# Expert weights in twenty places of 1 MB instead of ten of 2 MB

## The edit

The ring has twenty places of 1 MB; each old place is cut in two. An expert has twelve chunks, eight of w_gate_up and four of w_down, with 8 KB in one piece per partition; the two halves of an old chunk take alternate pieces of 8 KB in memory. PE waits for and releases each half by itself. The last chunk is no longer cut in four pieces of 4 KB per partition; like all others it is loaded as 1 MB chunks. The matmuls and their order stay.

```diff
-EXPERT_CHUNKS = 6
-RING = 10
+EXPERT_CHUNKS = 12
+GATE_CHUNKS = 8
+RING = 20
...
-        chunks = [ring[:, i] for i in range(LOW)]
-        chunks += [sb("chunk8", [P, 4, D], at=top[0])[:, :, :], sb("chunk9", [P, 4, D], at=late_at)[:, :, :]]
+        places = [ring[:, i] for i in range(LOW)]
+        places += [sb("chunk8", [P, 4, D], at=top[0])[:, :, :], sb("chunk9", [P, 4, D], at=late_at)[:, :, :]]
+        chunks = [place[:, 2 * h:2 * h + 2, :] for place in places for h in range(2)]
...
-            src, k = (w_gu, i) if i < 4 else (w_dn, i - 4)
+            src, k = (w_gu, i) if i < GATE_CHUNKS else (w_dn, i - GATE_CHUNKS)
             src = src[e] if isinstance(e, int) else src[bass.ds(e, 1)].rearrange("a p k n -> (a p) k n")
-            return eng.dma_start(chunks[s].rearrange("p k n -> p (k n)"), src[:, k, :]).then_inc(ring_landed[s], 16)
+            src = src[:, k // 2, 2 * D * (k % 2):2 * D * (k % 2 + 1)]
+            return eng.dma_start(chunks[s].rearrange("p k n -> p (k n)"), src).then_inc(ring_landed[s], 16)
 
         def load_first(eng, j):
 
-            return load_chunk(eng, j // EXPERT_CHUNKS, j % EXPERT_CHUNKS, j)
+            for c in (2 * j, 2 * j + 1):
+                load_chunk(eng, c // EXPERT_CHUNKS, c % EXPERT_CHUNKS, c)
...
-                if c < LEFT * EXPERT_CHUNKS - 1:
-                    load_chunk(sp, NE - LEFT + q, k, c % RING)
-                else:
-                    for r in range(4):
-                        sp.dma_start(chunks[c % RING][:, r, :], w_dn[NE - 1][:, 1, D * r:D * (r + 1)]).then_inc(part_landed[r], 16)
+                load_chunk(sp, NE - LEFT + q, k, c % RING)
...
-                for i in range(4):
+                for i in range(GATE_CHUNKS):
                     w = landed(i)
-                    for r in range(2):
-                        x = xe[:, 2 * (i % 2) + r, i // 2, :]
-                        halves(GATE_BANK, x, w[:, 2 * r, :], False)
-                        m = halves(UP_BANK, x, w[:, 2 * r + 1, :], False)
-                    m.then_inc(e_mul, 1)
+                    x = xe[:, i % 4, i // 4, :]
+                    halves(GATE_BANK, x, w[:, 0, :], False)
+                    halves(UP_BANK, x, w[:, 1, :], False).then_inc(e_mul, 1)
...
-            def down(n, turned_rows, landed):
-                pe.wait_ge(e_at, n + 1)
-                for i in range(2):
+            def down(turned_rows, landed, first, count):
+                for i in range(first, first + count):
                     w = landed(i)
-                    for r in range(4):
-                        m = halves(Y_BANK, turned_rows[:, r, i, :], w[:, r, :], i == r == 0)
+                    for h in range(2):
+                        m = halves(Y_BANK, turned_rows[:, 2 * (i % 2) + h, i // 2, :], w[:, h, :], i == h == 0)
                     m.then_inc(e_mul, 1)
```

More of the change, by code:

```diff
@@ L377, in build @@
         e_y, e_sc = sem("y_copied"), sem("scattered")
-        part_landed = [sem(f"last_chunk_landed{i}") for i in range(4)]
         s_last, s_yg = sem("last_block_scattered"), sem("rows_weighted")
@@ L447, in last_order @@
         def last_order(c):
-            return (c // 4, c % 4) if c < 8 else ((c - 8) // 2, 4 + c % 2)
+            return divmod(c, GATE_CHUNKS) if c < 2 * GATE_CHUNKS else ((c - 2 * GATE_CHUNKS) // 4, GATE_CHUNKS + c % 4)
         def expert_of(n):
@@ L551, in _ @@
                 q, k = last_order(c)
-                if c < LEFT * EXPERT_CHUNKS - 1:
-                    load_chunk(sp, NE - LEFT + q, k, c % RING)
-                else:
-                    for r in range(4):
-                        sp.dma_start(chunks[c % RING][:, r, :], w_dn[NE - 1][:, 1, D * r:D * (r + 1)]).then_inc(part_landed[r], 16)
-            sp.wait_ge(e_mul, more_rounds * (PITCH * EXPERT_CHUNKS) + ((NE - 2) * EXPERT_CHUNKS + 8))
+                load_chunk(sp, NE - LEFT + q, k, c % RING)
+            sp.wait_ge(e_mul, more_rounds * (PITCH * EXPERT_CHUNKS) + ((NE - 2) * EXPERT_CHUNKS + 2 * GATE_CHUNKS))
             sp.dma_start(gfin[:, :], ins["norm_final"].partition_broadcast(P)).then_inc(s_gf, 16)
@@ L973, in expert @@
                 turn_tokens(n + 1)
-                down(n, aT, lambda i: chunk_landed(pe, b, par, 4 + i))
+                pe.wait_ge(e_at, n + 1)
+                down(aT, lambda i: chunk_landed(pe, b, par, GATE_CHUNKS + i), 0, 4)
             def last_two(b):
                 n = b * UNROLL + 1
-                gate_up(n - 1, 0, lambda i: chunk_landed(pe, b, i // EXPERT_CHUNKS, i % EXPERT_CHUNKS))
+                landed = lambda c: chunk_landed(pe, b, c // EXPERT_CHUNKS, c % EXPERT_CHUNKS)
+                gate_up(n - 1, 0, landed)
                 gather(n)
@@ L986, in last_two @@
                 turn_tokens(n)
-                gate_up(n, 1, lambda i: chunk_landed(pe, b, (i + 4) // EXPERT_CHUNKS, (i + 4) % EXPERT_CHUNKS))
+                gate_up(n, 1, lambda i: landed(GATE_CHUNKS + i))
                 pe.wait_ge(e_at, n)
[L989 to L992, removed]
+                down(aT, lambda i: landed(2 * GATE_CHUNKS + i), 0, 2)
                 turn_weights(n, 1)
                 turn_rows(n, False)
[L995 to L998, removed]
+                down(aT, lambda i: landed(2 * GATE_CHUNKS + i), 2, 2)
                 pe.wait_ge(e_y, n + 1)
                 pe.wait_ge(e_at, n + 1)
[L1001 to L1008, removed]
+                down(aT_last, lambda i: landed(2 * GATE_CHUNKS + 4 + i), 0, 4)
                 for t in range(NT):
@@ L1228, in last_two @@
                 copy_rows(n, aT_last)
-                copy_y(n - 1, EXPERT_CHUNKS + 4, y_sb)
+                copy_y(n - 1, EXPERT_CHUNKS + GATE_CHUNKS, y_sb)
                 copy_y(n, EXPERT_CHUNKS, y_last)
@@ L1543, in expert @@
                 prepare(n + 1, (par + 1) % UNROLL)
-                activate(n, par, 4)
+                activate(n, par, GATE_CHUNKS)
             def last_two(n):
                 prepare(n, 1)
-                activate(n - 1, 0, 4)
-                activate(n, 1, 2)
+                activate(n - 1, 0, GATE_CHUNKS)
+                activate(n, 1, 2 * GATE_CHUNKS - EXPERT_CHUNKS)
             dve.sem_inc(e_u, 1)
```

## The program it belongs to

```python
def moe_ffn(h, w_router, b_router, w_gate_up, b_gate_up, w_down, b_down):
    hf = h.reshape(B * S, D)
    logits = (hf @ w_router + b_router).astype(jnp.float32)
    top_val, top_idx = lax.top_k(logits, TOP_K)            # 4 of 32
    weights = jax.nn.softmax(top_val, axis=-1)
    combine = jnp.sum(jax.nn.one_hot(top_idx, N_EXPERTS) * weights[..., None], axis=1)
    out = jnp.zeros_like(hf)
    for e in range(N_EXPERTS):
        y = clamped_swiglu(hf @ w_gate_up[e] + b_gate_up[e]) @ w_down[e] + b_down[e]
        out = out + combine[:, e:e + 1] * y
    return out
...
x = x + moe_ffn(rms_norm(x, norm_ffn), ...)
return rms_norm(x, norm_final)
```

## The kernel as it stood

| | before |
|---|---|
| median of 3 runs | 1178.01 us |
| profiled execution | 1175.91 us |
| its span | 1173.6 us |
| PE busy | 1117.3 us (95%) |
| DVE / ACT busy | 263.1 us (22%) / 178.5 us (15%) |
| moved by DMA | 440.96 MB in 52337 packets, mean 376 GB/s |
| 2 MB loads from issue to landing (ring, w_gate_up) | median 40.2 us |

### Its profile

The page is one execution under the profiler, slowest core; times in us unless marked ns, Lnnn a source line. Parts: engine busy times, 40 slices in busy tenths (PEclk is TensorE's granted clock), DMA queues, the critical chain, the costliest instruction groups (busy, mean ns, idle before and its releaser), DMA issues.

```text
span 1173.6 us, 13484 instructions
## 1 busy us (share of the span) xinstructions
PE 1117.3 (95%) x5467; PEld 491.5 (42%) x5467; DVE 263.1 (22%) x548; ACT 178.5 (15%) x391; POOL 24.5 (2%) x47
## 2 busy tenths in 40 slices
PE   7999999999999999999999999999999999999997
PEld 5988778743333333333333333333333333333332
DVE  2435665442111111121111111111111111111112
ACT  2422332021111111111111111111111111111102
POOL 0340000000000000000000000000000000000000
PEclk9999999999999999999999999999999999999999
DMA  9644524688999999999999999999999999999996
GB/s 323 244 156 163 215 72 144 237 345 359 429 432 431 431 431 432 432 429 432 433 430 431 432 432 430 431 432 432 430 432 432 430 431 432 433 429 432 432 429 269
DMA packets 52337, 440.96 MB, mean 376 GB/s; under 512 B 9958, under 2 KB 11288, under 8 KB 27864
## 3 DMA queue, kind: packets, MB, share of 16 engines
q1 hardware_dynamic: 51556, 439.60, 89.8%
q0 software_dynamic: 528, 0.92, 0.3%
q10 hardware_dynamic: 228, 0.09, 0.0%
HBM read 439.15 MB, written 1.05 MB: 375 GB/s over the span
## 4 chain that ended last, share of the span: by engine, by line
PE 59%; DMA 32%; DVE 6%; ACT 1%; issue 1%; DVEq 0%; SPq 0%
PE ps L902 34%; DMA ring<-in_w_gate_up 25%; PE ps L573 9%; DMA chunk<-in_w_gate_up 4%; DMA ring<-in_w_down 4%; PE ps L815 2%; PE ps L833 2%; PE ps L923 2%; DVE a_sb L1539 2%; DVE g_sb L1535 1%; DVE g_sb L1531 1%; PE ps L953 1%; PE ps L621 1%; ACT s_sb L1195 1%; PE ps L916 1%
## 5 line engine op out<-in xcount | busy, mean ns | idle before, releaser
L902 PE MATMUL ps<-ring,xe 128*64 128x512 f32 x1664 | 367.5, 594 | 22.0 <-DMA ring<-in_w_gate_up 22.0
L902 PEld LDWEIGHTS ps<-ring,xe 128*64 128x64 f32 x1664 | 117.5, 137 | 256.6 <-issue 204.2
L1531 DVE TENSOR_SCALAR g_sb<-ps 128x512 f32<-128x512 f32 x32 | 22.1, 692 | 740.6 <-PE ps L902 740.6
L902 PE MATMUL ps<-ring,aT 128*64 128x512 f32 x768 | 170.1, 595 | 0.0
L573 PE MATMUL ps<-bufB,raw 128*128 128x256 f32 x512 | 112.8, 379 | 0.0
L573 PEld LDWEIGHTS ps<-bufB,raw 128*128 128x128 f32 x512 | 96.3, 190 | 12.6
L1195 ACT ACTIVATE s_sb<-g_sb 128x512 f32<-128x512 f32 x32 | 20.1, 629 | 495.0 <-DVE g_sb L1531 495.0
L902 PEld LDWEIGHTS ps<-ring,aT 128*64 128x64 f32 x768 | 53.0, 137 | 100.0 <-issue 100.0
L902 PE MATMUL ps<-chunk,xe 128*64 128x512 f32 x384 | 85.3, 594 | 5.4 <-DMA chunk<-in_w_gate_up 5.4
L923 PE MATMUL ps<-y_sb,scat 64*128 64x512 f32 x256 | 72.0, 640 | 0.0
L902 PE MATMUL ps<-bufB,onehot 128*64 128x512 f32 x256 | 60.4, 592 | 0.1
(11 more groups left out here) (243 smaller groups left out, 681.6 us busy)
## 6 DMA issues: line engine op xcount, KB each, us to landing
ring<-in_w_gate_up SPq DMA_DIRECT2D x104, 2048.0 KB, 40.2
ring<-in_w_down SPq DMA_DIRECT2D x49, 2048.0 KB, 40.1
chunk<-in_w_gate_up SPq DMA_DIRECT2D x24, 2048.0 KB, 38.8
chunk<-in_w_down SPq DMA_DIRECT2D x14, 2048.0 KB, 41.2
raw<-in_w_in SPq DMA_DIRECT2D x18, 1024.0 KB, 7.1
raw<-in_w_out SPq DMA_DIRECT2D x4, 1024.0 KB, 5.2
raw<-in_w_mem_kv SPq DMA_DIRECT2D x2, 1024.0 KB, 6.6
raw<-in_w_up_nsa SPq DMA_DIRECT2D x4, 512.0 KB, 6.4
```

What stands on the lines that cost most here:

```text
L902: m = pe.matmul(ps[SLOTS * h:SLOTS * (h + 1), bank, :], lhs, rhs[:, 512 * h:512 * (h + 1)], start=start, stop=True, skip_group_check=True)
L1531: dve.tensor_scalar(g_sb[:, :], ps[:, GATE_BANK, :], LIMIT, None, ALU.min).then_inc(e_g, 1)
```

## On the chip

About level: a run takes 0.47% more time than it did.

| | before | after |
|---|---|---|
| median of 6 runs | 1177.97 us (1176.01 to 1179.39) | 1183.22 us (1182.05 to 1184.53) |
| ratio | | 1.0047, 95% interval 1.0034 to 1.0059 |
| span of the profiled execution | 1173.6 us | 1179.9 us |

The account below looks back on a forecast made before the run. The DMA engines were taken to bound the kernel from 280 us on: 1178.0 + 9 for smaller pieces - 1.8 for earlier release - 0.3 at the end = about 1185 us, range 1175.5 to 1192 us.

Parts of the forecast that it names:

- the DMA engines bound the kernel: From 280 us to the end of the weight stream, DMA share is 1.01 at 431 GB/s, so bytes per second decide the time.
- pieces of half the size would lower their rate: Weight stream: 8 KB pieces instead of 16 KB move an estimated 425.5 GB/s instead of 431, 1.3% less.
- PE close behind the stream: From 280 us PE is busy 836.55 of 875 us, stopping for gate-and-up chunks at most 1.2 us at once, 22.0 in all.
- the price of the smaller pieces on the stream: On 880 us of stream, 8 KB pieces cost up to 11.5 us more; 9 us was taken.
- a straight line through 16 KB pieces and a window of 4 us at the end: Per-piece engine time: 0.608 us for 16 KB and 0.158 us for 4 KB give 0.308 us for 8 KB.
- a doubt about the window: The 4 KB window is only 4 us long and final norm weights may share it; hence 9 us, not 11.5.
- the earlier release of the first place: At 270 to 275 us DMA engines wait half idle; a half-size place comes free about 1.8 us sooner.
- The 0.3 us at the end: Last 32 matmuls on PE, 7.09 us from 1155.71: four pieces each waited for save perhaps 0.3 us.
- What was held to be no gain: Inside the stream PE's waits become shorter, but this gains nothing while the stream sets the pace.
- The rival: Stream: 8 KB pieces move as fast as 16 KB, only 2.1 us of gains remain, 1176 us; no separate chance given.

## Afterwards

### Why the prediction was right, and which term was too large

**The direction and its cause.** The prediction was that the DMA engines bound the kernel and that pieces of half the size would lower their rate. That is the main cause: with pieces of 8 KB the full stream moves 427 GB/s instead of 431, the weights of one expert take 29.435 us instead of 29.171 us, and this is worth 8.0 us over the 30.3 experts of the stream. With the pieces halved and the loads left at 2 MB, the expert took 29.40 us and the kernel 1184.74 us, 8.1 us over the 1176.68 us of the kernel before beside it; 7.0 us of this is the slower stream, and for 1.1 us, a dip at 280 to 300 us, no cause was found. So the smaller pieces are enough by themselves.

**Who was waiting.** The prediction called PE close behind the stream from 280 us on. Until about 660 us PE was not waiting for the stream at all: it worked through what the ring had fetched ahead, at 26.95 us per expert in both kernels, while the DMA engines were full and could not keep up. From 688 us on (660 us after the change) the stream set the beat. The bound was named rightly, for the stream had no gap in either part, and its length decides the time; but PE has 2.2 us in hand per expert.

**What a piece costs.** Two more kernels give the rate at other counts: one with loads of 2 MB in pieces of 8 KB, one with loads of 2 MB in pieces of 4 KB (in the latter the rows of the weights meet other elements of the tokens, with the instructions as before). All four points lie on one line, within what can be read, once the small packet that ends each load on every engine is counted as one more packet. Per expert and DMA engine:

```
                                pieces  loads  packets  us per expert   ns per added packet
16 KB, 2 MB loads (before)          48      6       54         29.171
 8 KB, 2 MB loads                   96      6      102         29.402   0.231/48  = 4.8
 8 KB, 1 MB loads (after)           96     12      108         29.435   0.264/54  = 4.9
 4 KB, 2 MB loads                  192      6      198         29.848   0.677/144 = 4.7
```

The section "Why small descriptors are slow (HBM only)" of the Trainium skill's page "DMA: Bandwidth & Descriptors" states a fixed overhead of about 3 cycles per packet, and besides it 32 bytes of descriptor metadata for each DMA operation. At the 850 MHz and 32 bytes per cycle that the same page of the Trainium skill gives for the fabric these are 3.5 ns and, if the metadata moves like data, 1.2 ns, together an estimate of 4.7 ns. The runs agree with the sum: they measured 4.7 to 4.9 ns. Which part of it is which no run here shows.

The line also says what is left without any packet cost: 29.171 - 54 x 0.0048 = 28.91 us for 12.58 MB, or 435 GB/s. The section "Where 436 GB/s comes from" of the same page of the Trainium skill states a ceiling of 435.2 GB/s for the ports into the on-chip memory, and the extrapolation agrees.

**The size.** 1185 us was predicted and 1183.22 us measured. The term that was too large is the price of the smaller pieces on the stream: 9 us were taken, and 8.0 us were measured. It came from a straight line through 16 KB pieces and a window of 4 us at the end, in which 4 KB pieces moved at 415 GB/s. A whole stream of 4 KB pieces moves at 12.58 MB / 29.848 us = 421.6 GB/s. The line by itself gave 11.5 us (11.4 us by its own figures), 3.5 us too much; it was cut to 9 us on a doubt about the window and not on a measurement. That doubt was right, and the size of the cut was luck. Windows of 4 us scatter: in the stream of 16 KB pieces itself they read as little as 414 GB/s and as much as 446, and in a stream of 4 KB pieces 417 to 424. The window at the end had a DMA share of 1.01, where a whole stream of 4 KB pieces has 1.02, which fits a window that was not quite full. The measured terms, 8.0 less 1.4 for the earlier release and less 0.3 at the end, make the 6.3 us by which the spans of the profiled executions differ; the medians differ by 5.25 us, and where the other 1.0 us lies is within the spread of the runs.

**What was given back.** The prediction took 1.8 us for the earlier release of the first place, and the first issue in the loop came at 269.67 us instead of 271.49 us, 1.8 us sooner. The step was right, and its worth in bytes a little smaller: by 280 us the DMA engines had moved 0.59 MB more, 1.4 us of the stream. With the release put back to pairs of places the first issue came at 271.74 us, the DMA engines were again half idle at 270 to 275 us, and the kernel took 1184.61 us. The gain is taken once, because only there do the DMA engines wait for a place. The 0.3 us at the end, for pieces waited for one by one, was a guess without a sum behind it; 0.28 us was measured.

**What was held to be no gain.** PE's waits of up to 1.2 us in the stream became waits of up to 0.5 us, and nothing came of it: the next bytes arrive when the stream brings them. Finer places let PE start earlier on a chunk, but the end of the chunk still comes with its last byte.

**The rival.** That 8 KB pieces move as fast as 16 KB ones, with 1176 us as the time, fell with the 29.40 us per expert when only the pieces were halved. Other causes fell too. With ten places of 1 MB, and so short issues on SyncE (a median of 0.33 us instead of 1.9 us), the expert still took 29.435 us, so it is not the queue of the issuing engine. With one unbroken megabyte read per load, in a kernel whose weight rows meet other elements of the tokens, it took 29.436 us, so it is not the alternate reading of memory.

### What to carry to other kernels

When the DMA engines are full without a gap, count packets, which for pieces of 4 to 16 KB means the pieces of each partition: here each cost about 4.8 ns on its engine, 0.8% of a 16 KB piece of 0.61 us, 1.6% of one of 8 KB and 3.1% of one of 4 KB, and the completion of each load counted as one more. Smaller places in a ring gain only where the DMA engines stand still for want of a place, and that gain is taken once (1.4 us here), while the price is paid on every byte (8.0 us), those that are fetched ahead included. Where both are wanted, look for a finer release at the start alone, with the large pieces kept in the loop; that was not tried. To see the pace of a stream, take the stretch in which the reader waits for it: here the first 13 steps from expert to expert took 26.95 us in both kernels.

### What the runs showed of the hardware that was not expected

- Loads of 64 partitions in place of 128, with pieces of the same 16 KB, halved the rate: 215 GB/s with the DMA share at 1.01, and the kernel took 2089.88 us. The table "Rules for kernel authors" of the Trainium skill's page "DMA: Bandwidth & Descriptors" says of two transfers to disjoint partition halves "Don't bother", as both use the same engines. The run agrees, and shows the price here: half the rate. Why each piece took twice as long was not looked into.
- SyncE's issues of loads lengthened from 0.33 us to 1.9 us (median) with twenty places of 1 MB, and to 4.3 us with ten places of 2 MB in pieces of 8 KB. With ten places of 1 MB they were at 0.33 us again, so it is a matter of how much is open; how much the queue takes was not measured. It cost nothing in the loop: with short and with long issues alike the expert took 29.435 us.
- The end of a load is nearly free: the kernel after has six more loads per expert than the run with 8 KB pieces and 2 MB loads, and takes 0.033 us more per expert, 5 to 6 ns for each load on every engine. The Trainium skill's page "DMA: Bandwidth & Descriptors", section "Anatomy of one DMA", which tells of loads issued from GpSimd, holds the semaphore write to be a bubble of about one cycle and essentially free; the runs agree that it is small, but the whole end of a load measured about as much as any other packet.
